# The last expert's rows by a 0/1 product, the other rows gathered in its turn, one split moved into the turn

**Profiler page.** The page is one execution under the profiler, slowest core; times in us unless marked ns, Lnnn a source line. Parts: engine busy times, 40 slices in busy tenths (PEclk is TensorE's granted clock), DMA queues, the critical chain, the costliest instruction groups (busy, mean ns, idle before and its releaser), DMA issues.

```text
span 2213.0 us, 30883 instructions
## 1 busy us (share of the span) xinstructions
PE 2171.3 (98%) x11392; PEld 1810.0 (82%) x11392; DVE 1730.2 (78%) x2006; ACT 1434.1 (65%) x1597; POOL 56.1 (3%) x72
## 2 busy tenths in 40 slices
PE   9999999999999999999999999999999999999998
PEld 6788897678888888888888887779978898987888
DVE  7665556688888898888888889867667886776886
ACT  6644444667777777777777777656565556565654
POOL 2000000020000000000000003000000000000000
PEclk9999999999999999999999999999999999999999
DMA  9755555269999999999999999843135454224451
GB/s 383 273 187 189 190 190 179 103 254 389 365 390 368 396 367 388 370 384 378 369 387 363 395 362 402 325 179 127 68 133 200 175 206 147 86 105 154 189 189 59
DMA packets 83235, 573.26 MB, mean 259 GB/s; under 512 B 9712, under 2 KB 10336, under 8 KB 17936
## 3 DMA queue, kind: packets, MB, share of 16 engines
q1 hardware_dynamic: 77472, 545.29, 64.7%
q0 software_dynamic: 5376, 26.12, 3.2%
q10 hardware_dynamic: 288, 0.52, 0.1%
HBM read 564.03 MB, written 17.83 MB: 263 GB/s over the span
## 4 chain that ended last, share of the span: by engine, by line
PE 88%; DVE 6%; ACT 4%; issue 2%; DMA 1%; SPq 0%; ACTq 0%; DVEq 0%
PE bank L810 64%; PE bank L876 10%; PE bank L878 5%; DVE w_lo L540 2%; ACT w_hi L535 2%; PE bank L1163 1%; PE bank L1288 1%; PE bank L1298 1%; DVE R L2051 1%; PE bank L1203 1%; DVE arena L2062 1%; ACT arena L1505 1%; DMA raw<-in_wu_qkv 1%; PE bank L779 1%; ACT L535 0%
## 5 line engine op out<-in xcount | busy, mean ns | idle before, releaser
L540 DVE TENSOR_TENSOR w_lo<-raw,w_hi 128x2048 fp32r<-128x2048 f32 x505 | 1155.5, 2299 | 262.4 <-ACT w_hi L535 260.8
L535 ACT CAST w_hi<-raw 128x2048 fp32r<-128x2048 f32 x505 | 963.4, 1911 | 343.3 <-PE bank L810 260.4
L810 PE MATMUL bank<-w_hi,xT 128*128 128x512 f32 x2368 | 754.1, 393 | 6.5 <-DVE w_lo L540 4.6
L810 PEld LDWEIGHTS bank<-w_hi,xT 128*128 128x128 f32 x2368 | 444.5, 188 | 113.5 <-DVE w_lo L540 13.5
L810 PE MATMUL bank<-w_lo,xT 128*128 128x512 f32 x1184 | 461.1, 389 | 0.0
L810 PE MATMUL bank<-w_hi,aT_hi 128*128 128x512 f32 x864 | 343.9, 398 | 1.0 <-DVE w_lo L540 1.0
L876 PE MATMUL bank<-xT,w_hi 128*128 128x512 f32 x960 | 340.3, 398 | 0.8 <-issue 0.4
L810 PE MATMUL bank<-w_hi,aT_lo 128*128 128x512 f32 x864 | 337.3, 390 | 0.0
L810 PE MATMUL bank<-w_lo,aT_hi 128*128 128x512 f32 x864 | 336.5, 390 | 0.0
L878 PE MATMUL bank<-xT,w_lo 128*128 128x256 f32 x960 | 269.5, 281 | 0.0
L810 PEld LDWEIGHTS bank<-w_lo,xT 128*128 128x128 f32 x1184 | 222.5, 188 | 44.2 <-issue 0.5
(11 more groups left out here) (346 smaller groups left out, 1717.0 us busy)
## 6 DMA issues: line engine op xcount, KB each, us to landing
raw<-in_wu_eg SPq DMA_DIRECT2D x112, 1024.0 KB, 7.2
raw<-in_wu_eu SPq DMA_DIRECT2D x112, 1024.0 KB, 7.1
raw<-in_wu_ed SPq DMA_DIRECT2D x112, 1024.0 KB, 7.2
raw<-in_wu_up SPq DMA_DIRECT2D x44, 1024.0 KB, 4.8
raw<-in_wu_ffn_gu SPq DMA_DIRECT2D x28, 1024.0 KB, 4.8
raw<-in_wu_in SPq DMA_DIRECT2D x28, 1024.0 KB, 4.9
raw<-in_wu_down SPq DMA_DIRECT2D x22, 1024.0 KB, 4.8
raw<-in_wu_ffn_d SPq DMA_DIRECT2D x14, 1024.0 KB, 4.8
```

Source lines behind the costliest of these rows:

```text
L535: nc.scalar.copy(w_hi[:, place(i), :], src).then_inc(*E.hi.mark("unit", i))
L540: nc.vector.tensor_tensor(w_lo[:, place(i), :], raw[:, i % RAW, :], w_hi[:, place(i), :].bitcast(F32), ALU.subtract) \
L810: mm = nc.tensor.matmul(o, l[i], r[j], start=(first and n == 0), stop=(last and n == 2), skip_group_check=not lone)
```

**Starting point.**

| What | Value |
|---|---|
| time, median of 3 | 2213.39 us |
| profiled execution: its own time | 2214.84 us |
| profiled execution: span | 2213.0 us |
| PE busy | 2171.3 us (98%) |
| DVE busy | 1730.2 us (78%) |
| ACT busy | 1434.1 us (65%) |
| POOL busy | 56.1 us (3%) |
| granted TensorE clock, mean | 0.999 |
| 600 to 1300 us, inside the expert loop: PE busy, DMA share | 698.98 us of 700; 0.97 |
| 1330 to 1365 us, in the last turn: PE busy, POOL busy | 32.91 us of 35; 17.66 us |
| 1427 to 1450 us, behind the loop: PE busy | 16.08 us of 23 |
| ScalarE behind the loop: value load of the branch issued, first instruction behind the branch | 1428.20, 1431.96 us |
| first VectorE add of a high row (L2685) | 1437.33 us |

**Task.**

```python
def moe_swiglu(x, w_router, w_gate, w_up, w_down):
    logits = (x @ w_router).astype(jnp.float32)
    top_v, top_i = lax.top_k(logits, TOP_K)              # TOP_K = 2, N_EXPERTS = 8
    top_w = jax.nn.softmax(top_v, axis=-1)
    gates = jnp.sum(jax.nn.one_hot(top_i, N_EXPERTS, dtype=jnp.float32) * top_w[..., None], axis=-2)
    out = jnp.zeros_like(x)
    for e in range(N_EXPERTS):
        out = out + gates[..., e:e + 1].astype(x.dtype) * swiglu(x, w_gate[e], w_up[e], w_down[e])
    return out
# in the block:
    x = layer_norm(alpha * x + f, ln_ffn_g[i], ln_ffn_b[i])
    x = x + (p[i] @ w_ple_proj[i]) * jax.nn.sigmoid(x @ w_ple_gate[i])
```

**Change tried.** The rows of the last expert no longer go through DRAM. GpSimd builds a 0/1 matrix from the positions of the tokens in the last expert, TensorE multiplies it with `ye`, and ScalarE scales the four results into `last_part`. All rows of the other experts, low and high, are gathered, scaled and added by GpSimd during the last turn, one tile after the other. The split of the third unit of each turn moves from the end of the turn before to the start of its own turn, on ScalarE and on VectorE; the same unit behind the loop is split after the layer norm of the second tile. The second embedding product goes behind the turning of tile 0.

```diff
@@ SyncE, behind the loop
                 if unit_at[key] == after + RAW:
-                    sp.wait_ge(*M.free[1].at("moe", "ye", 1))
-                    sp.dma_start(yg[NE * S:NE * S + P, :], moe["ye"]).then_inc(*M.put.mark("last"))
                     overflow_loads()
-                    for t in range(NT):
-                        sp.wait_ge(*high_in[t].at(t))
@@ GpSimd
+            def choose_last():
+                gp.wait_ge(*posx_ready.at())
+                nc.gpsimd.tensor_copy(pos_last, posx[:, :, NE - 1]).then_inc(*pool_step.mark())
...
+                nc.gpsimd.tensor_scalar(last_sel.rearrange("s (t p) -> s p t", t=NT), last_slots.rearrange("s (p t) -> s p t", t=NT),
+                                        C("row"), None, ALU.is_equal).then_inc(*last_sel_ready.mark())
+            def weigh_last():
...
+                nc.gpsimd.tensor_tensor(w_last, whi, is_last, ALU.mult).then_inc(*w_last_ready.mark())
+                gp.wait_ge(*w_last_ready.at())
+                nc.gpsimd.tensor_tensor(whi, whi, w_last, ALU.subtract).then_inc(*pool_step.mark())
             def collect():
...
-                for t in range(NT):
-                    fetch(0, t, low_in)
-                gp.wait_ge(*low_in.last())
                 gp.wait_ge(*M.act.at("scaled"))
-                for t in range(NT):
-                    y = moe["y"][:, 0, t, :]
-                    nc.gpsimd.tensor_scalar(y, y, wlo[:, t:t + 1], None, ALU.mult).then_inc(*low_scaled.mark(t))
-                for t in range(NT):
-                    gp.wait_ge(*low_scaled.at(t))
-                    nc.gpsimd.tensor_tensor(R[:, t, :], R[:, t, :], moe["y"][:, 0, t, :], ALU.add).then_inc(*low_added.mark(t))
-                gp.wait_ge(*M.put.at("last"))
-                for t in range(NT):
-                    fetch(1, t, high_in[t])
+                for n in range(2 * NT):
+                    which, t = n // NT, n % NT
+                    y, w = moe["y"][:, 0, t, :], (wlo, whi)[which]
+                    if which:
+                        gp.wait_ge(*rows_added.at(0, t))
+                    gp.indirect_dma_start(y, None, yg if which else yg[0:NE * S, :],
+                                          bass.IndirectOffsetOnAxis(ap=y_rows[:, n:n + 1], axis=0)).then_inc(*rows_in[n].mark())
+                    gp.wait_ge(*rows_in[n].at())
+                    nc.gpsimd.tensor_scalar(y, y, w[:, t:t + 1], None, ALU.mult).then_inc(*rows_scaled.mark(which, t))
+                    gp.wait_ge(*rows_scaled.at(which, t))
+                    nc.gpsimd.tensor_tensor(R[:, t, :], R[:, t, :], y, ALU.add).then_inc(*rows_added.mark(which, t))
@@ TensorE, behind the loop and ahead of the branch
+            def last_rows():
+                pe.wait_ge(*last_sel_ready.at())
+                for t in range(NT):
+                    for nb in range(2):
+                        pe.wait_ge(*M.free[nb].at("moe", "ye", nb))
+                        o = open_bank(M, 4 + 2 * t + nb)
+                        nc.tensor.matmul(o[:, :], last_sel[:, t * P:(t + 1) * P], moe["ye"][:, nb * 512:(nb + 1) * 512],
+                                         start=True, stop=True).then_inc(*M.groups.mark("last", t, nb))
@@ TensorE, embedding_gate
                 embeddings(L, 0)
-                if L:
-                    embeddings(L, 1)
-                    idle_products(3, 512, 512)
                 turn_tile(stage, 0, ready, half=(lambda t: x_half.at(L, "ffn", t)) if L else None)
-                if L == 0:
-                    embeddings(L, 1)
-                else:
-                    idle_products(3, 256, 256)
+                embeddings(L, 1)
@@ ScalarE, experts(): start and end of a turn
+                else:
+                    i = base + SPLIT - 1
+                    src = wait_loaded(E, ac, i)
+                    ac.wait_ge(*turn_before(E.groups, tag, "dn", EXP_STEPS - 1))
+                    nc.scalar.copy(w_hi[:, place(i), :], src).then_inc(*E.hi.mark("unit", i))
...
-                walk("dn", EXP_STEPS - 1, 1)
+                if E is V:
+                    walk("dn", EXP_STEPS - 1, 1)
@@ ScalarE, behind the loop
+                    want_root()
+                    ac.wait_ge(*w_last_ready.at())
+                    for t in range(NT):
+                        for nb in range(2):
+                            b = 4 + 2 * t + nb
+                            ac.wait_ge(*M.groups.at("last", t, nb))
+                            nc.scalar.activation(last_part[:, t, nb * 512:(nb + 1) * 512], bank[b][:, :], ACT.Identity,
+                                                 scale=w_last[:, t:t + 1]).then_inc(*M.free[b].mark("last", t, nb))
                     ac.wait_ge(*flag_done.at())
                     r = ac.value_load(flag_i[0:1, 0:1], min_val=0, max_val=1)
                     with ac.If(r > 0):
...
-                    want_root()
+                        want_root()
                     norm_root(L, "ffn", 0)
                     copy_T((L, "ffn"), L, 0)
                     norm_root(L, "ffn", 1)
+                    split_hi(M, ac, after + SPLIT - 1)
                     copy_T((L, "ffn"), L, 1)
@@ VectorE, experts(): start and end of a turn
+                else:
+                    split_lo(E, ve, base + SPLIT - 1)
...
-                walk("dn", EXP_STEPS - 1, 1)
+                if E is V:
+                    walk("dn", EXP_STEPS - 1, 1)
@@ VectorE, behind the loop
                     def take_rows(t, nb, total):
-                        ve.wait_ge(*high_in[t].at(t))
-                        ve.wait_ge(*low_added.at(t))
+                        ve.wait_ge(*rows_added.at(1, t))
+                        ve.wait_ge(*M.free[4 + 2 * t + nb].at("last", t, nb))
                         cols = slice(nb * 512, (nb + 1) * 512)
-                        chain(V_.scalar_tensor_tensor(R[:, t, cols], moe["y"][:, 1, t, cols], whi[:, t:t + 1], R[:, t, cols],
+                        chain(V_.scalar_tensor_tensor(R[:, t, cols], last_part[:, t, cols], 1.0, R[:, t, cols],
                                                       ALU.mult, ALU.add, accum_out=total))
...
                     tile_normed(L, "ffn", 4 * L + 2, 1)
+                    split_lo(M, ve, after + SPLIT - 1)
                     rest_T((L, "ffn"), L, 1)
```

More of the change, by code:

```diff
@@ L109, in constants @@
     parts["sin2"] = np.sin(tab)
+    parts["row"] = p
     parts["ln_eps"] = np.full((P, 1), LN_EPS)
@@ L309, in build_program @@
         yg = nc.dram_tensor("y_by_expert", [(NE + 1) * S, DM], F32, kind="Internal").ap()
+        slots = nc.dram_tensor("slots_of_last", [S], F32, kind="Internal").ap()
         def blocks_of(a, first):
@@ L314, in build_program @@
         xg_next, yg_before, yg_own = blocks_of(xg, 1), blocks_of(yg, 0), blocks_of(yg, 1)
+        last_slots, last_sel = moe["lgT"], arena[:, 512:768]
+        last_part = moe["y"][:, 1, :, :]
         turned_in = carve(0, [("w", (4, 4, P))])["w"]
@@ L349, in build_program @@
         w1, w2, swap, wlo, whi = sm(NT), sm(NT), sm(NT), sm(NT), sm(NT)
+        is_last, in_block, w_last, pos_last = sm(NT), sm(NT), sm(NT), sm(NT)
         memb, posx = sm(NT, NE), sm(NT, NE)
@@ L412, in build_program @@
         filled, xg_put, xt_in = ev.new("rows_filled", 16), ev.new("xg_scattered", 16), ev.new("xt_loaded", 16)
-        low_in, high_in = ev.new("low_rows_in", 16), [ev.new(f"high_rows_in{t}", 16) for t in range(NT)]
-        low_scaled, low_added = ev.new("low_scaled"), ev.new("low_added")
+        rows_in = [ev.new(f"rows_in{n}", 16) for n in range(2 * NT)]
+        rows_scaled, rows_added = ev.new("rows_scaled"), ev.new("rows_added")
+        posx_ready, slots_out, slots_in = ev.new("posx_ready"), ev.new("last_slots_stored", 16), ev.new("last_slots_loaded", 16)
+        last_sel_ready, pool_step, w_last_ready = ev.new("last_sel_ready"), ev.new("pool_step"), ev.new("w_last_ready")
         angles, angles_done = ev.new("angles"), ev.new("angles_done")
@@ L422, in turn_before @@
         def turn_before(event, *key):
+            seen = event.ev.seen
             sem, v = event.at(*key)
+            event.ev.seen = seen
             return sem, v - plan.per.get(event.name, 0)
@@ L494, in key_of @@
         def key_of(i):
-            if i >= after and i - after < SPLIT:
+            if i >= after and i - after < SPLIT - 1:
                 return expert_base + TURN + i - after
@@ L571, in overflow_loads @@
                 with sp.If(r > 0):
-                    sp.wait_ge(*M.put.at("last"))
+                    sp.wait_ge(*M.free[1].at("moe", "ye", 1))
                     sp.dma_start(yg_own[0, P:S, :], moe["ye"]).then_inc(*V.put.mark("first"))
@@ L588, in overflow_loads @@
                             .then_inc(*V.loaded[i % RAW].mark("again"))
-                    sp.wait_ge(*V.lo.at("again", SPLIT - 1))
+                    sp.wait_ge(*V.lo.at("again", SPLIT - 2))
             again = [(arr, idx) for key, arr, idx in stream_order() if arr and after <= unit_at[key] < after + RAW]
```

(39 more changed lines are left out.)

**Estimate beforehand.** TensorE was taken to bound the expert loop, a chain of transfers the stretch behind it. 2213.4 - 3 (tail) - 1 (GpSimd's adds) + 8 (boundaries) = 2217 us; forecast 2216.5 us, range 2207 to 2222.

**After the run.** The kernel needs nearly the same time, 0.19% more.

| What | Before | After |
|---|---|---|
| time, median of 20 runs each | 2214.49 us (2213.3 to 2217.09) | 2218.98 us (2215.74 to 2221.62) |
| ratio, with its 95% interval | | 1.0019 (1.0013 to 1.0025) |
| profiled execution: its own time, span | 2214.84, 2213.0 us | 2218.07, 2216.2 us |
| PE busy | 2171.3 us | 2168.6 us |
| POOL busy | 56.1 us | 83.0 us |

What follows compares the result with a forecast made beforehand.

Steps and rivals of the forecast that it cites:

- Boundaries, 8 us added: Start of each turn: table load precedes the moved cast, TensorE waits 1.4 us instead of 0.2, at seven boundaries: 8 us added.
- GpSimd's adds, 1 us saved: Last turn: four adds, each behind its own gather, are caught up one by one, where two in a row cost TensorE 2.1 us.
- The tail, 3 us saved: Behind the loop: store and gather (8.3 us) leave; products, evictions and the exposed branch replace them; 3 us saved.
- The sum: Whole kernel: 2213.4 us, less 3 for the tail and 1 for the adds, plus 8 for the boundaries, gives 2217 us.
- The other side, 2207 us: Turn starts and tail: table load does not precede the moved cast, boundaries stay unchanged, tail saves 5 us: 2207 us.

**Why the prediction was right in its sum and off in its terms.**

The main cause of the measured outcome is the moved split. At the top of the loop body ScalarE loads an activation table (1.28 us) before its first instruction; the change made the cast of the turn's third unit that first instruction. A turn of 119.32 us became one of 120.07, over seven boundaries 5.3 us. With this move alone the kernel took 2220.03 us, with everything but this move 2213.14 us (before: 2215.26 beside them), and with the move kept but the loads taken out of the loop 2208.14 us.

- **Boundaries, 8 us added: the mechanism was right, the size too large.** A turn works through 42 units of weights. The prediction had TensorE wait 1.4 us for the third unit, whose split was moved, in place of 0.2 us for the fourth; it stands idle for 1.29 to 1.34 us. But the step from there to 8 us took the idle time shown in one row before, 0.21 us, for all that the load had cost before. With the loads taken out of the changed kernel's loop a turn takes 118.65 us; against that the kernel before lost 0.67 us a turn and the changed one 1.42. The difference, 0.75 us seven times, is 5.3 us, where the sum had 8. The row of 0.21 us shows less than was lost, since the row of a product is 0.39 us long while products start 0.23 us apart: by their starts TensorE lost 0.48 us there, and most of the rest soon after. The Trainium skill's "ScalarE: Activation LUTs" (section "What ACT_TABLE_LOAD costs") gives a load about 1.28 us and a drain of about 1.38 us besides; the first agrees with 1283 ns here, the second doesn't show, since the cast starts 0.01 us behind the load.
- **GpSimd's adds, 1 us saved: wrong in sign.** The prediction held that four adds, spread out, would be caught up one by one, where two in a row had cost TensorE 2.1 us. TensorE stood idle for 0.50 to 0.59 us behind each of the four, 2.2 us in all, and lost more than the idle time shows: the last turn is 3.39 us longer than a plain one, 2.66 before, so 0.7 us were lost. With the split moved alone, and GpSimd's work as before, it is 2.66 us longer again. In the first turn stands one more wait, 0.60 us idle and 1.1 us by the starts of the products; the prediction had nothing there. ScalarE's cast waited 2.09 us for a weight transfer while GpSimd's two transfers for the 0/1 matrix ran; with the split moved alone ScalarE waits for no transfer in this turn. That these two transfers delay the weights is argued, not shown: no run takes them out alone.
- **The tail, 3 us saved: right in kind, 2 us in its place.** The prediction expected store and gather (8.3 us) to leave and the branch, hidden under them until then, to come into the open: evictions ending near 1433 us, the layer norm's first ScalarE work near 1436. Less the 6.62 us by which the changed kernel's trace is late there, they came at 1433.0 and 1436.8; ScalarE stood idle for 3.80 us between them. The turning of tile 0 came 2.4 us nearer to the last products and the next layer 2.0 us nearer. With the branch left out on all engines the kernel took 2215.16 us in place of 2218.98. The Trainium skill's "Runtime: NRT & Kernel Launch" (section "Instruction fetch mechanics") says that a taken branch whose target isn't in the instruction memory waits for it to be fetched by DMA. The four transfers of kind `instruction` between 1436 and 1444 us, against one without the branch, agree with that, but no row shows that the idle time waits for them.
- **The sum.** 5.3 us for the boundaries, 0.7 and 1.1 for GpSimd's work in the last and the first turn, 2.0 off in the tail make 5.1 us; the prediction's terms made 4. The medians differ by 4.5 us and the traces by 4.65; at 480 us, ahead of all these terms, the changed kernel's trace was 0.5 us ahead, a difference between two executions that no term explains. That the sum came so near is partly luck: the boundaries were taken 2.7 us too high and GpSimd's work 2.8 us too low. The forecast of 2216.5 us started from 2213.39 us, the median of three runs, where twenty give 2214.49; it lies 2.5 us under the measured time, within the range of 2207 to 2222. The ratio, 1.0019 (1.0013 to 1.0025), lies at the edge between "within 0.2%", to which 0.37 was given, and "slower", to which 0.40 was given.
- **The other side, 2207 us** if the load did not come ahead of the cast: this is about what the kernel takes with the loads out of the loop, 2208.14 us, though for another reason, since there no load comes at all. Its tail of 5 us saved, against 3 in the sum, had no row behind it; the tail saved 2.0.

**What to carry to other kernels.**

In this loop the first ScalarE instruction of the body waited for a table load, though it was a cast: the last activation ahead of the loop was an Exp, the last one in the body a Silu, and one small Silu ahead of the loop took the load away. So look for the load in the trace before moving work across the boundary of a loop. The idle time in front of one instruction was less than what the stage lost (0.21 us shown, 0.67 us a turn): compare periods. When a transfer on the critical path is taken away, ask what has been running under it; here the tail came 6.1 us nearer without the branch and 2.4 us with it, so the branch took over half of the gain.

**What the runs showed of the hardware.**

A turn of the kernel before, with two table loads, took 0.67 us more than a turn of the changed kernel without them, though ScalarE was busy for 65% of the span only; one extra activation of 128x1 ahead of the changed kernel's loop removed both.

A VectorE split of 128x2048 took 3.91 us beside a GpSimd add of 128x1024 that took 2.60 us, and 2.29 us by itself.

The granted clock fell for single short stretches, in different places and not in all executions. In one of them TensorE had been busy all through the 4 us before. In the profiled execution of before (stretches: PE busy, PEld, DVE, ACT, POOL, then the granted clock, DMA share, GB/s):

```profile
1510.00:1514.00 4.00, 4.00 (x37) 4.00 (x37) 2.11 (x1) 3.98 (x7) 0.00 (x0) 1.00 0.48 201
1514.00:1518.00 4.00, 4.00 (x25) 4.00 (x25) 3.89 (x11) 3.97 (x5) 0.00 (x0) 0.63 0.64 233
```

0.63 is a mean of 2.4 GHz and, for most of the stretch, 1.2 GHz. It took 1.5 us there (the two traces come that much closer between 1515 and 1518 us), and the changed kernel's profiled execution had none: spans of two single traces can mislead by a third of an effect of this size, and the medians decide.
